# A decoder layer on 8 cores: the keys' norm by one bfloat16 product per head pair

**Profile.** One profiled execution on the slowest core, in us unless ns is written; L12 is line 12 of the kernel. 1 busy time (PEld: TensorE's weight loads), 2 busy tenths in 40 slices (PEclk: granted clock), 3 DMA queues, 4 the chain that ended last, 5 costly groups with the idle time before them and its releaser, 6 DMA issues.

```text
span 1664.0 us, 33551 instructions; the slowest of 8 cores (1642.8 to 1664.0 us)
## 1 busy us (share of the span) xinstructions
PE 1438.7 (86%) x13424; PEld 733.8 (44%) x13424; DVE 845.6 (51%) x1517; ACT 741.9 (45%) x1354; POOL 47.5 (3%) x92
## 2 busy tenths in 40 slices
PE   4686567789889988899989999899899999998996
PEld 2332356663344344443434455534444555444442
DVE  2457755445265754336285754363758544633232
ACT  4654455314266623335466434453764354424021
POOL 1000000000000000001000000010000000100000
PEclk9876555558998998799999999899999999998998
DMA  9965640135994765636422421155222311452241
GB/s 200 183 188 133 148 133 28 34 85 146 215 219 123 188 171 128 150 118 216 163 77 101 144 111 53 68 208 181 89 76 94 133 56 40 156 202 76 102 152 57
DMA packets 60837, 214.15 MB, mean 129 GB/s; under 512 B 20624, under 2 KB 29200, under 8 KB 44176
## 3 DMA queue, kind: packets, MB, share of 16 engines
q1 hardware_dynamic: 44384, 126.19, 22.0%
q0 software_dynamic: 12272, 58.56, 17.3%
q10 hardware_dynamic: 4032, 27.26, 5.1%
HBM read 198.13 MB, written 48.44 MB: 148 GB/s over the span
## 4 chain that ended last, share of the span: by engine, by line
PE 73%; DVE 10%; ACT 8%; issue 5%; DMA 3%; SPq 0%; ACTq 0%; DVEq 0%; POOL 0%; POOLq 0%
PE ps L1240 14%; PE ps L1256 14%; PE ps L1164 7%; PE ps L881 5%; PE ps L767 5%; PE ps L1207 3%; PE ps L978 2%; DMA sb_xring<-wbfx 2%; PE ps L1218 2%; PE ps L1109 1%; PE ps L859 1%; PE ps L1055 1%; DVE sb_arx L1799 1%; PE ps L954 1%; PE ps L966 1%
## 5 line engine op out<-in xcount | busy, mean ns | idle before, releaser
L1240 PE MATMUL ps<-sb_hT,sb_yring 128*128 128x512 bf16 x1024 | 250.3, 393 | 0.9 <-ACT sb_hT L1588 0.9
L1256 PE MATMUL ps<-sb_yring,sb_ary 128*128 128x512 bf16 x1024 | 239.4, 385 | 1.2 <-DVE sb_ary L1939 0.7
L1939 DVE TENSOR_TENSOR sb_ary<-sb_ary 128x512 bf16<-128x512 f32 x128 | 87.4, 689 | 133.6 <-ACT sb_ary L1594 133.0
L1594 ACT ACTIVATE sb_ary<-ps 128x512 f32<-128x512 f32 x128 | 75.9, 595 | 175.1 <-PE ps L1240 163.8
L1256 PEld LDWEIGHTS ps<-sb_yring,sb_ary 128*128 128x128 bf16 x1024 | 95.7, 99 | 117.5 <-issue 15.1
L1240 PEld LDWEIGHTS ps<-sb_hT,sb_yring 128*128 128x128 bf16 x1024 | 96.0, 100 | 116.2 <-issue 20.2
L1164 PE MATMUL ps<-sb_hT,sb_yring 128*128 128x512 bf16 x512 | 125.8, 394 | 4.3 <-DVE sb_oT L1834 2.0
L1913 DVE SCALAR_TENSOR_TENSOR sb_ary<-sb_ary,ps 128x512 f32<-128x512 f32 x64 | 43.5, 684 | 111.2 <-PE ps L1207 103.7
L1950 DVE TENSOR_TENSOR sb_ary<-sb_ary,ps 128x512 f32<-128x512 f32 x64 | 43.7, 686 | 109.5 <-PE ps L1256 109.3
L1799 DVE TENSOR_TENSOR sb_arx<-ps,sb_arx 128x512 bf16<-128x512 f32 x80 | 55.2, 690 | 76.3 <-PE ps L978 75.8
L1455 ACT CAST sb_arx<-ps 128x512 bf16<-128x512 f32 x80 | 46.7, 584 | 103.8 <-PE ps L966 103.2
(11 more groups left out here) (415 smaller groups left out, 2475.9 us busy)
## 6 DMA issues: line engine op xcount, KB each, us to landing
sb_yring<-wbf SPq DMA_DIRECT2D x54, 1024.0 KB, 4.9
sb_xring<-wbfx ACTq DMA_DIRECT2D x24, 1024.0 KB, 5.6
sb_yring<-wy POOLq DMA_DIRECT2D x18, 1024.0 KB, 12.0
wbf<-sb_yring SPq DMA_DIRECT2D x18, 1024.0 KB, 7.1
sb_yring<-wbf SPq DMA_DIRECT2D x24, 768.0 KB, 6.2
sb_ary<-xp POOLq DMA_DIRECT2D x16, 512.0 KB, 6.7
y_p<-sb_ary POOLq DMA_DIRECT2D x16, 512.0 KB, 3.3
sb_yring<-wy POOLq DMA_DIRECT2D x8, 768.0 KB, 11.6
```

Source lines behind the costliest of these rows:

```text
L1240: m = e.matmul(p, wu[:, k, (fb % 4) * 128:(fb % 4 + 1) * 128], h[:, k, 0:n], start=k == 0, stop=k == 7)
L1256: m = e.matmul(p, M.aT[:, k, i * 128:i * 128 + r], wd[k // 8][:, k % 8, :], start=k == 0, stop=k == 15)
L1594: e.activation(M.rl[s % 2][:, 0:n], pst[next(bank)][:, 0:n], AF.Relu)._wait_ge(*on("up_mm", b, s)).then_inc(*inc("rl", b, s))
L1939: e.tensor_tensor(M.aT[:, s % 16, 0:n], rl, rl, ALU.mult)._wait_ge(*on("rl", b, s)).then_inc(*inc("aT", b, s))
```

**Timings so far.**

| | before |
|---|---|
| time, median of 3 runs (lowest to highest) | 1671.63 us (1667.23 to 1678.75) |
| profiled execution, its own time | 1665.59 us |
| its span on the slowest core | 1664.0 us |
| TensorE busy (matmul) | 1438.7 us, 86% |
| VectorE busy | 845.6 us, 51% |
| ScalarE busy | 741.9 us, 45% |
| chain that ended last: TensorE, VectorE, ScalarE, issue, DMA | 73%, 10%, 8%, 5%, 3% |
| granted TensorE clock, mean of core 4 | 0.879 |

**Reference program.**

```python
h = _rmsnorm(x, norm_mix_g)
u = jnp.einsum('btd,dc->btc', h, w_in)
...
r, k, v = xm[..., :s1], xm[..., s1:s2], xm[..., s2:s3]
logw = -DECAY_SCALE * jax.nn.sigmoid(w_decay0 + jnp.tanh(wd) @ w_decay_up)
a = jax.nn.sigmoid(a0 + ad @ w_aaa_up)
...
kk = (k * k_k).reshape(hs)                      # (B, T, 8 heads, 64)
kk = kk / jnp.maximum(jnp.sqrt(jnp.sum(jnp.square(kk), axis=-1, keepdims=True)), 1e-12)
...
sk = jnp.einsum('bhij,bhj->bhi', S, kkt)
S = S * wt[:, :, None, :] - sk[..., None] * (kkt * at)[:, :, None, :] + vt[..., None] * kt[:, :, None, :]
```

**Modification.** The sums of squares are made by four separate products with a 128x128 matrix that has two blocks of ones, so that every partition holds the sum of its own head. Maximum, logarithm and exponential are then taken of four tiles of 128 partitions; the four spread products are gone, and the key is multiplied by the tile in SBUF. For the prompt blocks the four products use banks 4, 2, 3 and again 4; two of the four tiles lie in memory that the stage writes last (`B.bt`), which a wait on `keys.at` guards.

```diff
 
 
 
-Banks = collections.namedtuple("Banks", "x kt su att ms rb n2 pd pa rn bs var gate lag")
-
-PROMPT_BANKS = Banks((0, 1), (2, 3), (2, 3), 4, 4, (2, 3), (4, 0), (2, 0), (3, 0), (4, 0), (2, 3), 4, (2, 3), 2)
-SAMPLE_BANKS = Banks((5, 6), (7, 7), (6, 7), 6, 6, (7, 7), (7, 192), (7, 0), (7, 64), (7, 128), (6, 6), 7, (6, 6), 1)
+Banks = collections.namedtuple("Banks", "x kt su att ms rb n2 pd pa bs var gate lag")
+
+PROMPT_BANKS = Banks((0, 1), (2, 3), (2, 3), 4, 4, (2, 3), ((4, 0), (2, 0), (3, 0), (4, 0)), (2, 0), (3, 0), (2, 3), 4, (2, 3), 2)
+SAMPLE_BANKS = Banks((5, 6), (7, 7), (6, 7), 6, 6, (7, 7), ((7, 128), (7, 192), (7, 256), (7, 320)), (7, 0), (7, 64), (6, 6), 7, (6, 6), 1)
 Group = collections.namedtuple("Group", "id n tiles rows csz nch nci nlev is_s")
 GR = [Group(b, 512, [4 * b + i for i in range(4)], 128, 64, 8, 2, 5, False) for b in range(4)] + [Group(4, 64, [16], 64, 4, 16, 1, 1, True)]
 
...
         def key_buffers(B, A, n):
             B.xk = four(A.f32, n)
             B.sgw, B.aa, B.Gt, B.km, B.xr, B.av = (two(A.f32, n) for _ in range(6))
-            B.kkn, B.rn8 = A.f32(n), A.f32(n)
+            B.rn = two(A.f32, n)
             B.kk2 = [a.bitcast(BF16)[:, 0:n] for a in (*B.Gt, *B.km)]
             B.xwa, B.xg = B.av
             B.mixed = lambda jb: B.xr[jb % 2] if jb < 4 else B.xk[jb - 4] if jb < 8 else B.av[jb % 2]
...
             B.gC = v4(A.f32(32))
             start = A.off
             key_buffers(B, A, n)
+            B.rn += [B.bt[:, 2:4, :].rearrange("p j c -> p (j c)").bitcast(F32), arx[:, 6656:7168]]
             A = Arena(arx, XA, start)
             B.y_sb = v4(A.f32(4 * n))
             over = A.off
...
             B.twa, B.sgd = A.bf(n), A.bf(n)
             start = A.off
             key_buffers(B, A, n)
+            B.rn += two(Arena(ary, 4096, 2048).f32, n)
             A = Arena(ary, 2048, start)
             B.y_sb = v4(A.f32(4 * n))
             post_buffers(B, A, n)
...
                 if i == 7:
                     for j in range(4):
                         e.wait_ge(*on("kk2", b, j))
-                        m = e.matmul(to(K.n2, slice(0, 8)), cst[:, C_SUM8 + 8 * j:C_SUM8 + 8 * j + 8], B.kk2[j][:, 0:n], start=j == 0, stop=j == 3)
-                    m.then_inc(*inc("n2_mm", b))
+                        if j == 3 and not g.is_s:
+                            e.wait_ge(*on("keys.n2", b, 0))
+                        e.matmul(to(K.n2[j]), cst[:, C_ONESBLK:C_ONESBLK + 128], B.kk2[j][:, 0:n], start=True, stop=True).then_inc(*inc("n2_mm", b, j))
                 yield
             for j in range(4):
                 if j and g.is_s:
...
                     e.wait_ge(*on("wgu"))
                     e.wait_ge(*on("twa0", b))
                     e.wait_ge(*on("twa1", b))
-                    if g.is_s:
-                        e.wait_ge(*on("keys.n2", b))
+                    e.wait_ge(*on("keys.n2", b, 3))
                 else:
-                    e.wait_ge(*(on("keys.kkn", b, j - 1) if g.is_s else on("lora.ta", b, j - 1)))
+                    e.wait_ge(*on("lora.ta", b, j - 1))
                 js = slice(j * 128, (j + 1) * 128)
                 e.matmul(to(K.pd), wlora[0:64, js], B.twa[0:64, 0:n], start=True, stop=True).then_inc(*inc("pd_mm", b, j))
                 if g.is_s:
                     e.wait_ge(*on("mix.xm", b, H1_ORDER[9 + j]))
                 e.matmul(to(aaa_at(g, j)), wlora[64:128, js], B.twa[64:128, 0:n], start=True, stop=True).then_inc(*inc("pa_mm", b, j))
                 yield
-                if j == 0:
-                    e.wait_ge(*on("rn8", b))
-                else:
-                    e.wait_ge(*on("keys.kkn", b, j - 1))
-                if g.is_s:
-                    e.wait_ge(*on("lora.ta", b, j))
-                e.matmul(to(K.rn), spread8(j), B.rn8[0:8, 0:n], start=True, stop=True).then_inc(*inc("rn_mm", b, j))
                 yield
 
 
...
                 mix(i)
                 if i == 9:
                     act_x_next(e, b, 0)
-                    rn8 = B.rn8[0:8, :]
-                    e.activation(rn8, rn8, AF.Ln)._wait_ge(*on("keys.n2", b)).then_inc(*inc("rn8_ln", b))
-                    e.activation(rn8, rn8, AF.Exp, bias=0.0, scale=-0.5)._wait_ge(*on("rn8_ln", b)).then_inc(*inc("rn8", b))
+                    for j in range(4):
+                        e.activation(B.rn[j], B.rn[j], AF.Ln)._wait_ge(*on("keys.n2", b, j)).then_inc(*inc("rn_ln", b, j))
+                    for j in range(4):
+                        e.activation(B.rn[j], B.rn[j], AF.Exp, bias=0.0, scale=-0.5)._wait_ge(*on("rn_ln", b, j)).then_inc(*inc("rn", b, j))
                 yield
             for j in range(4):
                 p = j % 2
...
                 yield
             for i in range(6, 10):
                 mix(i)
-                if i == 8:
-                    e.tensor_scalar(B.rn8[0:8, :], pst[K.n2[0]][0:8, K.n2[1]:K.n2[1] + n], 1e-24, None, ALU.max)._wait_ge(*on("n2_mm", b)).then_inc(*inc("keys.n2", b))
+                if i == 7:
+                    for j, (k, at) in enumerate(K.n2):
+                        e.tensor_scalar(B.rn[j], pst[k][:, at:at + n], 1e-24, None, ALU.max)._wait_ge(*on("n2_mm", b, 3 if g.is_s else j)).then_inc(*inc("keys.n2", b, j))
                 yield
             for j in range(4):
                 p = j % 2
                 Gi, aa, Gt, km, xr = (a[p] for a in (B.sgw, B.aa, B.Gt, B.km, B.xr))
-                kkn, xk = B.kkn, B.xk[j]
+                kkn, xk = B.rn[j], B.xk[j]
                 at, rt, bt, kt = (a[:, j, 0:n] for a in (B.at, B.rt, B.bt, B.kt))
                 mix(10 + j)
                 e.tensor_scalar(Gi, Gi, 0.5, 0.5, ALU.mult, ALU.add)._wait_ge(*on("lora.tw", b, j)).then_inc(*inc("keys.sg", b, j))
                 e.tensor_tensor_scan(Gi, cmask, Gi, 0.0, ALU.mult, ALU.add)._wait_ge(*on("keys.sg", b, j)).then_inc(*inc("keys.cs", b, j))
                 yield
                 e.tensor_tensor(km, km, xk, ALU.mult)._wait_ge(*on("lora.fa", b, j)).then_inc(*inc("keys.km", b, j))
-                if j:
-                    e.wait_ge(*on("keys.bt", b, j - 1))
-                e.scalar_tensor_tensor(kkn, xk, pv[:, PV_KK + j:PV_KK + j + 1], pst[K.rn[0]][:, K.rn[1]:K.rn[1] + n], ALU.mult, ALU.mult)._wait_ge(*on("rn_mm", b, j)).then_inc(*inc("keys.kkn", b, j))
+                e.scalar_tensor_tensor(kkn, xk, pv[:, PV_KK + j:PV_KK + j + 1], kkn, ALU.mult, ALU.mult)._wait_ge(*on("rn", b, j)).then_inc(*inc("keys.kkn", b, j))
                 e.wait_ge(*on("mix.xm", b, j))
                 e.scalar_tensor_tensor(B.pT[:, j, 0:n], xr, pv[:, PV_RK + j:PV_RK + j + 1], km, ALU.mult, ALU.mult)._wait_ge(*on("keys.km", b, j))
                 e.scalar_tensor_tensor(aa, aa, 1.0, kkn, ALU.add, ALU.mult)._wait_ge(*on("keys.kkn", b, j)).then_inc(*inc("keys.ka", b, j))
                 e.tensor_tensor(rt, xr, Gt, ALU.mult)._wait_ge(*on("decay.Gt", b, j))
                 e.tensor_tensor(chunks(at)[:, :, 1:csz], chunks(kkn)[:, :, 1:csz], chunks(Gt)[:, :, 0:csz - 1], ALU.mult)
-                e.tensor_copy(chunks(at)[:, :, 0], chunks(kkn)[:, :, 0])
+                e.tensor_copy(chunks(at)[:, :, 0], chunks(kkn)[:, :, 0]).then_inc(*inc("keys.at", b, j))
                 if g.is_s:
                     e.tensor_copy(B.GtT[:, j, :], Gt)
                 else:
                     e.tensor_copy(B.gC[:, j, :], chunks(Gt)[:, :, csz - 1])
                 e.tensor_tensor(kt, km, Gi, ALU.mult)._wait_ge(*on("decay.Gi", b, j))
+                e.wait_ge(*on("keys.at", b, j))
                 e.scalar_tensor_tensor(bt, aa, -0.5, Gi, ALU.mult, ALU.mult)._wait_ge(*on("keys.ka", b, j)).then_inc(*inc("keys.bt", b, j))
                 yield
 
```

More of the change, by code:

```diff
@@ L118 @@
     "po_half": "hgrn_pe", "po_mm": "hgrn_pe", "hst_pe": "hgrn_pe", "ms_mm": "hgrn_pe", "rb_mm": "hgrn_pe",
-    "n2_mm": "keys_pe", "pd_mm": "keys_pe", "pa_mm": "keys_pe", "rn_mm": "keys_pe", "h_tr_s": "h_tr",
-    "nrm_act": "norm_act", "rstd": "norm_act", "hT": "norm_act", "hT_s": "norm_act", "rn8": "lora", "rn8_ln": "lora", "tg": "lora", "twa0": "lora",
+    "n2_mm": "keys_pe", "pd_mm": "keys_pe", "pa_mm": "keys_pe", "h_tr_s": "h_tr",
+    "nrm_act": "norm_act", "rstd": "norm_act", "hT": "norm_act", "hT_s": "norm_act", "rn": "lora", "rn_ln": "lora", "tg": "lora", "twa0": "lora",
     "decay": "lora", "kk2": "lora", "rs8": "hg_act", "v_tm": "hg_act", "kt_tm": "hg_act", "sq": "hg_act", "rstd8_ln": "post_act", "rstd8": "post_act", "yc": "post_act", "ysq": "post_act",
```

**Outcome.** The edit hardly moved the run time (+0.35%).

The change makes the kernel slower by a third of a per cent. Over 20 runs each it took 1673.37 us (median), the kernel before 1667.85 us; the ratio is 1.0035, with a 95% interval of 1.0022 to 1.0049, so about 5.8 us (3.7 to 8.2). The ratios and intervals of this document compare only executions in which the cores of neither die ran at a lower granted clock. The profiled execution took 1676.11 us.

A forecast was written before the change was run, and what follows sets the result against it. The prediction took TensorE to bound the three later blocks' key stage and vector work the first block's. Its terms, -13.4 - 2 + 6 + 3 + 3 = -3.4 us, gave 1668 us, between 1657 and 1680 us.

The forecast's parts named there:

- the price of the removed products: Key stage's second half: dropping four spread products a block saves 13.4 us in three filled blocks, 2 us in sample group.
- the price of the burst: Key stage: ScalarE's eight functions for two delay mixing and tanh, costing 1 us per filled block, 3 us in the first.
- TensorE's wait for the first maximum: Key stage, fourth norm product: waiting for the first's bank costs 2 us a block, 6 us in the filled three.
- three further maxima a block: Key stage on VectorE: three further maxima, 2.0 us, fall where it has room, so nothing was charged.
- The way to slower: Every block: vector engines set the pace, wait and burst count fully, 23 us against 13.4, 1681 us; slower by over 1%: 0.11.

**Why the prediction was wrong.**

The forecast was 1668 us, a gain of 3.4 us on the 1671.63 us of the kernel before in its first three executions; over 20 executions the kernel took 1673.37 us against 1667.85 us, 5.8 us more by the ratio. The main cause is that the six further functions on ScalarE and one new wait on TensorE together cost 12.8 us, while the spread products that the change removes were worth 10.3 us and not the 15.4 us that the prediction counted. The first number is from the changed kernel without both (the fourth norm product two projections later, the logarithm and exponential of one tile in place of four): it ran at 0.9958 of the kernel before, the changed kernel at 1.0035. The second is from the kernel before without the spread products, at 0.9938. The steps that failed are the price of the removed products and the price of the burst. The sum of the prediction, term by term:

| term | forecast | measured |
|---|---|---|
| spread products removed | -13.4 - 2 = -15.4 us | -10.3 us (7.8 to 12.8 less) |
| TensorE's wait for the first maximum | +6 us | +2.7 us with the burst in place, +5.2 us without it |
| ScalarE's burst of eight functions for two | +6 us | +7.7 us with the wait in place, +10.2 us without it |
| these two together | +12 us | +12.8 us |
| three further maxima a block, and the other differences | 0 | +3.3 us, which the intervals don't settle |
| sum | -3.4 us | +5.8 us |

So 5.1 of the 9.2 us between forecast and result lie in the removed products. The wait and the burst came out almost right together, and that is luck: the one was priced too high and the other too low. "The stage" below is the stretch on VectorE from the mixing of the eighth projection to the last write of `bt`, and the filled blocks are blocks 1 to 3, where dense matmuls fill TensorE.

**ScalarE's burst: mis-sized.** The step said that six more functions of 0.63 us in a block cost 1 us where TensorE is filled and 3 us in the first block, 6 us in all, because TensorE's second pair of small products waits for the tanh behind them. Taking the six away shortened the stage by 3.0, 2.0, 2.5 and 3.0 us in blocks 0 to 3, and the kernel by 7.7 us (10.2 us where the other wait was gone too). So the first block was priced right and the filled ones at half of their cost or less. The burst was priced by one wait, that for the tanh, and that wait explains 4.3 us. A second one, which the step left out, explains another 4.4 us: ScalarE also makes the relu of the MLP, behind the burst, and TensorE waited 4.8 us for it in the changed kernel and 0.4 us with the six functions gone. VectorE can't make up for the delay either. Its work starts behind ScalarE's mixing of the eleventh projection, and that behind the burst. Before, it was busy 37.26 of 41.54 us from there to the end of block 3's stage, with TensorE busy throughout; with 4.2 us taken from TensorE the two are nearly level, and in the changed kernel VectorE was busy 36.85 of 38.35 us. In size the step had the burst too large, 3.8 us more than before: the eight functions took 4.26 us, where two had taken 1.29 us, so 3.0 us more. The Trainium skill, "ScalarE: Activation LUTs", section "What ACT_TABLE_LOAD costs", states that an ACTIVATE handles one element per cycle and lane whatever the function, and that back-to-back ones overlap by about 93 ns. The trace agrees: 8 partitions by 512 took 0.63 us and so did 128 by 512, and four in a row took 2.19 us, 0.52 us for each further one, which is 0.11 us less than one alone.

**The removed products: counted where they were not on the path.** This is the term that missed most. The step took 13.4 us for three filled blocks and 2 us for the sample group. The kernel before without these products ran at 0.9938, 10.3 us less. Only blocks 2 and 3 gave the full price, 4.5 and 4.2 us to the start of the recurrence. Block 1, where TensorE had been busy 39.28 of 40 us, gave nothing, and its recurrence began 1.1 us later: there TensorE, relieved, waited 3.75 us for VectorE. The fixed order of VectorE's program, which takes a whole key tile before the dense work behind it, set the pace there. The changed kernel has the same wait, 3.88 us on each of the 8 cores, and its recurrence began 4.1 us later in block 1. The products were also 1.06 us from start to start in place of the 1.12 us that the trace gives for one. The sample group's stage got 2.2 us shorter without the products, as the step said, but only 1.0 us shorter in the changed kernel.

**TensorE's wait for the first maximum: right in length.** The fourth norm product uses the bank of the first, so TensorE waits until VectorE has read it. The step said 2 us a block, 6 us in three. TensorE stood about 2 us ahead of the fourth norm product in each of the four blocks, 8.1 us in all. Taking that wait away shortened the filled blocks by 2.3 us each and the first by 0.4 us; the kernel gained 5.2 us where the burst was gone as well, and 2.7 us, inside the intervals, where it was not.

**The three further maxima: free in the filled blocks, as said, not in the first.** They put the mixing of the ninth projection in block 0 back by 2 us and lengthened its stage by 1.4 us (55.2 us in the changed kernel without wait and burst, 53.8 us in the kernel before without the products). In all they may cost 3.3 us (0.9958 against 0.9938), which the intervals don't settle.

**The way to slower** that was named, wait and burst in full in all four blocks, gave 23 us and 1681 us. Of these 23 us the stages show 17 (the four stages together are 9.9 us longer than before with both costs and 6.9 us shorter without them) and the time 12.8 us. The stages are read from one profiled execution of each kernel, and those of the kernel before and of the changed kernel lie 10.5 us apart (1665.59 and 1676.11 us). So the 9.9 us fit the executions that they are from, and the 5.8 us are the difference between typical ones.

"Perfetto Trace Analysis" of the Trainium skill, section "Optimization Strategy", says that a kernel can have several regimes, between which the most-contended engine changes. The rows show such a change through an edit: from the eleventh mixing to the end of block 3's stage the busiest engine was TensorE before (41.54 of 41.54 us) and VectorE in the changed kernel (36.85 of 38.35 us, TensorE 34.84).

**What to carry to other kernels.**

Compare the work that is taken from the binding engine with that engine's lead over the next one in the same stretch: here 41.54 us of TensorE stood against 37.26 us of VectorE, so 4.2 us off TensorE used the lead up. The lead is an upper bound: block 1 had one too (39.28 against 34.98 us of 40), and it gave nothing, because at one place in the fixed order TensorE now came 3.75 us ahead of VectorE. Price added work after that subtraction, by everything that stands behind it on its own engine, the work of other parts of the kernel included, and not by one wait alone. In this kernel an instruction on 128 partitions took as long as one on 8 (0.63 and 0.63 us on ScalarE, 0.68 and 0.67 us on VectorE, for 512 columns), so doing a small step "once per tile" rather than once per group multiplies it, and a burst of such steps ahead of the operation that starts the next chain delays the whole chain. A bank used again within one group of products turns the reader's place in another engine's program into a wait, here 8.1 us in four blocks; a distance of two projections removed it.

**What the runs showed that was not expected.**

A short wait of TensorE can cost more than itself. In the kernel without the spread products, the windows of core 0 around the wait in block 1 (us; busy us of PE, PEld, DVE, ACT, POOL; clock; DMA) are:

```profile
574.60:577.83 3.23, 3.23 (x16) 1.29 (x14) 3.21 (x5) 1.92 (x4) 0.00 (x0) 1.00 1.07 211
577.83:581.59 3.76, 0.01 (x1) 0.04 (x1) 3.76 (x9) 3.01 (x6) 0.00 (x0) 0.81 0.97 166
581.59:587.00 5.41, 5.39 (x13) 1.95 (x14) 5.38 (x10) 1.26 (x2) 0.00 (x0) 0.50 0.98 295
587.00:591.80 4.80, 4.80 (x26) 2.20 (x24) 3.55 (x8) 0.00 (x0) 0.00 (x0) 1.00 0.84 352
```

After 3.76 us in which TensorE did almost nothing, the granted clock was 0.50, 1.2 in place of 2.4 GHz, for the next 5.4 us: 13 matmuls in 5.41 us, then 26 in 4.80 us. At the full clock those 13 take 13 x 4.80 / 26 = 2.4 us, so 3 us were lost behind a wait of 3.75 us. It fits this that in block 1 the recurrence began later although TensorE had less to do. The changed kernel shows the same on its core 0: behind the wait of 3.88 us at this place the granted clock was 0.53 in the next 3.6 us. What this costs in time no run shows by itself. The Trainium skill, "TensorE: Matmul & The Clock Gate", section "What's actually happening", describes such a gate on the array's clock, set by how busy the array has been; the windows agree in that the low clock follows the idle stretch and ends while TensorE works.
